# The second convolution channel starts without a seed; one sigmoid, high parts of weights and copies change places

**Profiler page.** The page is one execution under the profiler, slowest core; times in us unless marked ns, Lnnn a source line. Parts: engine busy times, 40 slices in busy tenths (PEclk is TensorE's granted clock), DMA queues, the critical chain, the costliest instruction groups (busy, mean ns, idle before and its releaser), DMA issues.

```text
span 982.7 us, 13229 instructions; the slowest of 8 cores (980.0 to 982.7 us)
## 1 busy us (share of the span) xinstructions
PE 957.5 (97%) x5008; PEld 831.6 (85%) x5008; DVE 693.2 (71%) x923; ACT 467.8 (48%) x640; POOL 656.6 (67%) x540
## 2 busy tenths in 40 slices
PE   8999999999999999999999999999999999999997
PEld 7687888788788788999999999999877998777763
DVE  6986999999999999999797111267620075699851
ACT  7565446446446446653684000332230334777732
POOL 2058889889889889986996555279465257887400
PEclk9999999999999999999999999999999999999999
DMA  9413112112112112136666222122131213557371
GB/s 255 127 25 98 44 43 80 44 43 79 43 44 79 44 43 80 51 101 198 193 194 200 86 65 65 43 65 91 51 108 65 65 43 105 171 175 217 106 237 42
DMA packets 35519, 96.04 MB, mean 98 GB/s; under 512 B 3584, under 2 KB 12416, under 8 KB 35456
## 3 DMA queue, kind: packets, MB, share of 16 engines
q1 hardware_dynamic: 32144, 86.74, 29.2%
q10 hardware_dynamic: 3312, 8.46, 2.4%
HBM read 88.89 MB, written 6.29 MB: 97 GB/s over the span
## 4 chain that ended last, share of the span: by engine, by line
PE 50%; DVE 28%; POOL 10%; issue 7%; ACT 4%; DMA 1%; SPq 0%; DVEq 0%; ACTq 0%; POOLq 0%
PE psum L775 36%; DVE psum L1767 15%; PE psum L964 7%; POOL part L674 5%; PE psum L1094 3%; POOL W_lo L637 2%; POOL W_lo L640 2%; DVE prob L1951 2%; PE psum L796 1%; DVE W_lo L2033 1%; ACT W_hi L1174 1%; DMA W_raw<-in_w 1%; DVE Y L1771 1%; DVE XN L1648 1%; DVE R L1674 1%
## 5 line engine op out<-in xcount | busy, mean ns | idle before, releaser
L775 PE MATMUL psum<-U,W_hi 128*128 128x512 f32 (+1 forms) x1528 | 375.8, 368 | 7.0 <-DVE glu L1746 2.9
L1767 DVE SCALAR_TENSOR_TENSOR psum<-glu,vecs,psum 128x720 f32<-128x720 f32 x351 | 341.4, 973 | 19.7 <-issue 7.5
L775 PEld LDWEIGHTS psum<-U,W_hi 128*128 128x128 f32 x1528 | 275.2, 188 | 50.7 <-DVE glu L1746 4.3
L640 POOL TENSOR_TENSOR W_lo<-W_raw,W_hi 128x256 fp32r<-128x256 f32 x232 | 208.1, 928 | 52.9 <-ACT W_hi L1174 50.3
L674 POOL TENSOR_TENSOR part<-part,prod 128x720 f32<-128x720 f32 x112 | 195.7, 1747 | 50.8 <-ACT prod L1268 39.4
L775 PE MATMUL psum<-U,W_lo 128*128 128x512 f32 (+1 forms) x764 | 217.8, 366 | 0.0
L775 PEld LDWEIGHTS psum<-U,W_lo 128*128 128x128 f32 x764 | 139.9, 188 | 19.9
L637 POOL TENSOR_TENSOR W_lo<-W_raw,W_hi 128x1024 fp32r<-128x1024 f32 x44 | 105.9, 2409 | 46.3 <-ACT W_hi L1174 46.3
L1268 ACT ACTIVATE prod<-glu,vecs 128x720 f32<-128x720 f32 x112 | 97.5, 891 | 44.2 <-POOL part L674 44.2
L775 PE MATMUL psum<-UK,W_hi 128*128 128x352 f32 x480 | 107.6, 324 | 0.7 <-issue 0.6
L775 PE MATMUL psum<-UK,W_lo 128*128 128x352 f32 x368 | 89.2, 324 | 0.0
(11 more groups left out here) (231 smaller groups left out, 1435.8 us busy)
## 6 DMA issues: line engine op xcount, KB each, us to landing
W_raw<-in_w SPq DMA_DIRECT2D x110, 512.0 KB, 3.5
W<-in_w SPq DMA_DIRECT2D x15, 512.0 KB, 4.9
H<-in_w SPq DMA_DIRECT2D x13, 512.0 KB, 5.1
z_dram<-TMP ACTq DMA_DIRECT2D x15, 352.0 KB, 2.6
XF<-in_xT SPq DMA_DIRECT2D x7, 512.0 KB, 10.0
H<-in_xkT SPq DMA_DIRECT2D x8, 352.0 KB, 6.7
H<-z_dram ACTq DMA_DIRECT2D x4, 352.0 KB, 5.5
H<-z_dram SPq DMA_DIRECT2D x4, 352.0 KB, 3.6
```

What stands on the lines that cost most here:

```text
L640: last = pool.tensor_tensor(lo_of(n)[:, j, :], raw_of(n)[:, j, :], hi_of(n)[:, j, :].bitcast(F32), ALU.subtract)
L775: last = pe.matmul(acc[:, to:to + n_cols], w[:, n % PARTS, cols], xs, start=start and j == 0, stop=stop and j == 2)
L1767: dve.scalar_tensor_tensor(out=CONV, in0=src, scalar=vec(V_CW + c * TAPS + j), in1=CONV, op0=ALU.mult, op1=ALU.add).then_inc(conv_step, 1)
```

**Old kernel.**

| quantity | us |
|---|---|
| median of 3 runs | 985.4 |
| the profiled execution, its own time | 984.51 |
| its span, slowest core (0) | 982.7 |
| spans of the 8 cores | 980.0 to 982.7 |
| PE busy | 957.5 (97%) |
| DVE busy | 693.2 (71%) |
| POOL busy | 656.6 (67%) |
| ACT busy | 467.8 (48%) |
| PE busy in 345 to 468 us | 123.00 of 123 |
| PE busy in 512 to 636 us | 124.00 of 124 |

**Reference program.**

```python
def mixer_a(u, w_in, conv_w, conv_b, ln_g, ln_b, w_out):
    a, b, z = jnp.split(u @ w_in, 3, axis=-1)
    glu = a * jax.nn.sigmoid(b)
    y = lax.conv_general_dilated(
        glu, conv_w[:, None, :], window_strides=(1,),
        padding=[(CONV_WIDTH - 1, 0)],          # CONV_WIDTH = 31
        dimension_numbers=('NWC', 'WIO', 'NWC'),
        feature_group_count=CONV_CH)            # CONV_CH = 2048, depthwise
    y = jax.nn.silu(layernorm(y + conv_b, ln_g, ln_b))
    return (y * jax.nn.silu(z)) @ w_out
```

**Change tried.** Channel 1 too starts without a seed and adds `part` ahead of its last step. The sigmoid of channel 2 stands in the iteration of channel 1, behind its z. From channel 3 of the loop on, the seed of the channel before stands behind the second of the loop's two high parts instead of ahead of it; the wait of the first side product follows the new numbering. In the normalization's loop the copies of projection results 2 and 6 move, and one high part stands behind the copy of result 2.

```diff
--- before.py
+++ after.py
@@ -95,6 +95,7 @@
 QUARTERS = 4
 FIRST_PARTS = 2 * (QUARTERS - 1)
 STAT_BEFORE = 2
+UNSEEDED = 2
 AHEAD = 3
 
 
@@ -169,8 +170,8 @@
 Z_AFTER = Z_LAST[TRAIL - STATS_AT:]
 TRAIL_AT = dict(zip((3, 5), Z_AFTER[1:]))
 TRAIL_LOW = dict(zip((CENTERED + 3, CENTERED + 6, CT - 2), Z_AFTER))
-PROJ_AT = {7: 2, 8: 4, 9: 6}
-PROJ_NEXT = {5: 0, 6: 1, 7: 3, 8: 5, 9: 7}
+PROJ_AT = {7: (2,), 8: (4,)}
+PROJ_NEXT = {5: (0,), 6: (1,), 7: (3,), 8: (5, 6), 9: (7,)}
 
 
 BACK_AT = {B_OUTA + 2: (("z", 6),),
@@ -1252,10 +1253,10 @@
 
             def first_product(c):
                 halo(c)
-                if c == 2:
-                    act.wait_ge(conv_step, MAIN)
-                elif c > 2:
-                    act.wait_ge(conv_seed, c - 2)
+                if 2 <= c < 2 + UNSEEDED:
+                    act.wait_ge(conv_step, (c - 1) * MAIN)
+                elif c >= 2 + UNSEEDED:
+                    act.wait_ge(conv_seed, c - 1 - UNSEEDED)
                 act.wait_ge(glu_halo, 2 * (c + 1))
                 act.activation(part[:, c % 2, :], tap(c % 2, 0), ACT.Identity, scale=vec(V_CW + c * TAPS),
                                bias=vec(V_CB + c)).then_inc(part_first, 1)
@@ -1308,21 +1309,24 @@
             act.wait_ge(vecs_s, 16)
             first_product(0)
             side_products(0, *STAGES[0])
+            def sigmoid(c):
+
+                act.wait_ge(gemm_done, AT0["b", c] + 1)
+                act.wait_ge(glu_ready, 2 * c)
+                tables(SIGMOID)
+                act.activation(SIG[:, :], GB, ACT.Sigmoid).then_inc(sig_ready, 1)
+
             for c in range(1, CT):
                 n = AT0["b", c]
-                act.wait_ge(gemm_done, n + 1)
-                if c:
-                    act.wait_ge(glu_ready, 2 * c)
-                tables(SIGMOID)
-                act.activation(SIG[:, :], GB, ACT.Sigmoid).then_inc(sig_ready, 1)
+                if c != 2:
+                    sigmoid(c)
                 weights_hi(n + PARTS)
-                if c:
-                    if c == 1:
-                        side_products(0, *STAGES[1])
-                    side_products(c - 1, *STAGES[2])
-                    if 1 < c < CT - 1:
-                        seed(c - 1)
+                if c == 1:
+                    side_products(0, *STAGES[1])
+                side_products(c - 1, *STAGES[2])
                 weights_hi(n + 1 + PARTS)
+                if UNSEEDED < c < CT - 1:
+                    seed(c - 1)
                 if c == CT - 1:
                     z_out(Z_LAST[0], z_bank(0))
                     seed(c - 1)
@@ -1330,6 +1334,8 @@
                 side_products(c, *STAGES[0])
                 for z in Z_WITH[c]:
                     z_out(z, GZ)
+                if c == 1:
+                    sigmoid(2)
                 if c >= 2:
                     channel_square(c - 2)
                 if c == CT - 1:
@@ -1406,17 +1412,17 @@
             for c in range(CT + BEFORE_HI):
                 if c in TRAIL_AT:
                     z_trail(TRAIL_AT[c])
-                if c in PROJ_AT:
-                    proj_copy(PROJ_AT[c])
+                for m in PROJ_AT.get(c, ()):
+                    proj_copy(m)
+                if c == 7:
+                    weights_hi(Z_LAST[-1] + PARTS)
                 done = c - BEFORE_HI
                 if done >= 0:
                     ln_hi(done)
-                if c in PROJ_NEXT:
-                    proj_copy(PROJ_NEXT[c])
+                for m in PROJ_NEXT.get(c, ()):
+                    proj_copy(m)
                 if c + AHEAD < CT:
                     ln_silu(c + AHEAD)
-                if c == 6:
-                    weights_hi(Z_LAST[-1] + PARTS)
                 if done in LEAD_AT:
                     weights_hi(LEAD_AT[done])
 
@@ -1748,21 +1754,23 @@
             def convolve(c):
                 dve.wait_ge(glu_ready, 2 * (c + 1))
 
-                if c:
-                    dve.wait_ge(conv_seed, c)
+                if c >= UNSEEDED:
+                    dve.wait_ge(conv_seed, c + 1 - UNSEEDED)
                 dve.wait_ge(glu_halo, 2 * (c + 1))
-                done = c * (MAIN - 1) + (1 if c else 0)
+                done = c * (MAIN - 1) + min(c, UNSEEDED)
                 for t in range(MAIN):
                     j = SIDE + t
                     src = tap(c % 2, j)
                     if t:
                         dve.wait_ge(conv_step, done + t)
-                    if c == 0 and t == MAIN - 1:
-                        dve.wait_ge(part_add, SIDE - 1)
-                        dve.tensor_tensor(CONV, CONV, part[:, 0, :], ALU.add).then_inc(conv_step, 1)
-                        dve.wait_ge(conv_step, MAIN)
-                    if c == 0 and t == 0:
-                        dve.tensor_scalar(CONV, src, vec(V_CW + j), None, ALU.mult).then_inc(conv_step, 1)
+                    if c < UNSEEDED and t == MAIN - 1:
+                        dve.wait_ge(part_add, (c + 1) * (SIDE - 1))
+                        dve.tensor_tensor(CONV, CONV, part[:, c, :], ALU.add).then_inc(conv_step, 1)
+                        dve.wait_ge(conv_step, (c + 1) * MAIN)
+                    if c < UNSEEDED and t == 0:
+                        if c:
+                            dve.wait_ge(y_ready, 2 * c)
+                        dve.tensor_scalar(CONV, src, vec(V_CW + c * TAPS + j), None, ALU.mult).then_inc(conv_step, 1)
                     elif t < MAIN - 1:
                         dve.scalar_tensor_tensor(out=CONV, in0=src, scalar=vec(V_CW + c * TAPS + j), in1=CONV,
                                                  op0=ALU.mult, op1=ALU.add).then_inc(conv_step, 1)
```

**Estimate beforehand.** PE was taken to bound the kernel where the change acts; closing its gaps saves 0.9 (sigmoid) + 2.9 (DVE waits) + 0.6 (projection copy) = 4.4 us, so 985.4 - 4.4 = 981.0 us, range 979.3 to 984.3.

**Effect.** The edit hardly moved the run time (-0.48%).

The changed kernel takes 980.6 us against 985.4 us, a ratio of 0.9952 with a 95% interval of 0.9939 to 0.9965. The 981.0 us that were forecast are 0.4 us off. Both medians are over seven runs, of which two each are slow ones (1012 to 1084 us), in which the cores of one die run longer at a lower granted clock; the ratios here leave such runs out, and without them the medians are 985.2 and 980.6 us.

What follows compares the result with a forecast made beforehand.

Steps and rivals of the forecast that it cites:

- PE bounds, and only its gaps can be saved: Convolution stage: PE is busy for nearly all of it, so only its idle gaps can be saved.
- Early sigmoid of channel 2: Convolution, channel 1's iteration: sigmoid starts near 80 us instead of 88.20, so PE's wait of 0.9 us goes.
- Three waits for DVE: Convolution: PE's three waits for DVE to read the a accumulator, 2.9 us together, should close.
- DVE runs 7 us ahead for the rest of the convolution: From channel 1: begins 8 us earlier, pays one more pass of about 1.0 us, keeps about 7 us lead.
- The strongest other way: Later channels' seeds wait behind a high part, holding DVE back 0.5 us in each of 13; about 988 us; no separate chance.
- The copy of result 2 moved forward: Projection: copying result 2 ahead of a high part closes PE's wait of 0.6 us.

**Why the prediction was right.**

The main cause of the 4.8 us is that DVE no longer waits for the first seed, the copy of channel 1's `part` into the accumulator. With this seed alone taken away, PE reached the mean's statistic, its first matmul behind the convolution, 3.37 us earlier than in the kernel before; the whole change brought 4.44 us there. The forecast of 981.0 us came within 0.4 us, but with luck: the gain in the convolution was put 0.6 us too low and a gain of 0.6 us was expected from a projection copy that brought nothing, and these two errors cancelled. Below, "gate" is DVE's multiplication of a channel's a with its sigmoid, which frees the accumulators for PE.

**PE bounds, and only its gaps can be saved: right, with a condition.** PE worked without a pause but for its waits. But it waited for DVE in three places of nearly one microsecond each, at the gates of channels 6, 9 and 12, which means that over the channels the two engines keep nearly the same pace. DVE takes about 24.65 us a channel; PE waits where it has caught up with DVE. After the last such wait, PE's place is given by the gate of channel 12. In seven kernels that differ in this stretch by up to 4.4 us, PE reached the mean's statistic 125.2 us after that gate, even in the one with only the seed taken away, where PE rests there for 0.14 us, too short for the list of waits.

**Early sigmoid of channel 2, 0.9 us: right in effect on the wait, wrong in kind.** The wait closed, but moved alone the sigmoid brought 0.57 us in the convolution, and PE's waits for DVE rose from 2.8 us in three to 3.2 us in four (core 6). The 0.57 us are those by which DVE itself came earlier. What PE saves ahead of a wait for DVE, it waits there again, unless DVE comes earlier too.

**Three waits for DVE, 2.9 us: right in sign, undersized.** Added to the sigmoid they made 3.8 us; the convolution got 4.44 us shorter. What was mis-sized is the price of a wait, which is more than its listed idle time. With one step of DVE left out of the changed kernel, PE listed no wait in the convolution after 60 us, and the stretch took 435.2 us. Against it the kernel before took 4.97 us more, with 3.7 us listed in four waits, and the changed kernel 0.53 us more, with 0.3 us listed in one: each wait cost about 0.3 us beyond what is listed. The kernel with only the sigmoid moved agrees: 4.4 us more, with 3.2 us listed in four. DVE's lead at the gate of channel 12 gives the same gain (4.4 us), and it splits by parts: 3.37 us for the missing seed alone, 0.57 for the sigmoid alone, 0.52 for the seeds behind the high part (the changed kernel with these put back took 0.52 us more). Together 4.46 us.

**DVE runs 7 us ahead for the rest of the convolution: wrong from channel 4 on.** Channel 1 did begin 7.6 us earlier (89.77 us against 97.32, core 6), and the extra pass took 0.92 us. The lead was 6.6 us at the gate of channel 3 and 3.9 us at that of channel 4, because GpSimd had channel 2's part ready only at 117.15 us and DVE waited 2.58 us for the seed. With 7 us all waits for DVE should have closed; one of 0.3 us remained. With one DVE step of 1.0 us left out in channel 10, the stretch lost only 0.53 us more and PE became its own bound. So the loss of the lead cost PE no more than about 0.5 us.

**The strongest other way, seeds behind the high part costing 0.5 us a channel and 988 us in all: did not happen.** The new order gave 0.17 us in each of three channels with a z block instead. With the seeds put back, GpSimd's part is so late in such a channel that DVE starts right behind the seed. With the new order ScalarE hands GpSimd its next high part earlier: on core 6, between 60 and 470 us, GpSimd's waits for high parts were 40.2 us in 18 with the seeds put back and 8.0 us in 7 with the change. In exchange its waits for ScalarE's products rose from 39.4 us in 2 to 72.5 us in 14, so it does not wait less in all, but at other places; that this is what brings the part in time is an inference. The price of 988 us was also mis-added: the move concerns 12 channels and not 13, and the delay was put on top of 981.0 us in full, though it would first have used up the lead that the same prediction gave DVE.

**The copy of result 2 moved forward, 0.6 us: this step failed.** The wait that this copy ended did close, but the gain was nothing: with the copies and the high part back in their old places the kernel took 980.6 us, the same, and the projection stretch 146.87 us against 146.86. PE's 1.2 us of waiting for ACT only changed places, from 0.6 and 0.6 us, for the copies of results 2 and 6, to 0.3 and 0.9 us, for those of results 4 and 7. ACT works without a pause from the copy of result 2 to the last one (after the second copy it rests 0.8 us in either order), PE needs the last of them, and the move reorders work that is all ahead of it: the last copy started 17.57 us after PE's first projection matmul, against 17.62 in the old order. Taking a silu and a high part out of its way, by moving the last copy one iteration earlier, shortened the stretch by 1.1 us. The prediction looked at the one wait with ACT's name and a number on it, and not at the work left in ACT's queue behind it. The Trainium skill states (PSUM — Partial Sum Buffer, section Engine vs sequencer instructions) that ScalarE, VectorE and GpSimd have strict first-in-first-out queues. The trace agrees: in the changed kernel the last copy started only behind the silu and the high part that stand ahead of it, 17.57 us after PE's first projection matmul, while with both behind it it started at 16.6 us.

The Trainium skill also advises (Perfetto Trace Analysis, Identifying Performance Opportunities, Optimization Strategy) to look for the gaps on the engine that is optimized and for what each one waits on. The trace agrees as to where: each gap that the prediction used named the engine that ended it. How much a gap is worth had to be measured: closed alone, the sigmoid's gap of 0.9 us was worth 0.57.

**What to carry to other kernels.**

Where two engines keep nearly the same pace, take the last wait of the faster one and ask when the slower one reaches it. That shift is the gain, up to the point at which the faster engine runs free; an earlier wait that is closed alone comes back in the later ones. Before counting a wait behind an engine with a full queue as closed, sum the work up to the last result that the waiting engine needs; if the change only reorders that work, the gain is zero. And a head start lasts only as far as the next engine that feeds the chain: look at how busy that one is.

**What the runs showed beyond this.**

- A PE wait costs more than its listed idle time. Core 0 of the kernel before shows 0.88 us of idle time ahead of the matmul at 89.28 us. The groups of six matmuls start 1.36 us apart in the undisturbed flow; here they start at 86.88, 89.28 and 90.77, so the two intervals are 3.89 us instead of 2.72: 1.17 us lost for 0.88 listed. PE's matmuls are pipelined and their ends are modelled, so a listed gap is itself an estimate. Likewise the listed 0.3 us left after the change was worth 0.53 us when one DVE step less closed it.
- In the part after the gate stage's statistic the cores of one and the same kernel differ by 1.3 us: 341.7 us on five of the changed kernel's cores, 342.4 us on one, 343.0 us on two. Cores 1 and 5 of the changed kernel list 4.3 us of PE's waits for DVE's `qtok` copies, cores 0 and 4 list 3.2. The kernel before has such cores too: 343.0 us on two. As the time is that of the slowest core, this is an uncertainty of a microsecond that nothing in the change explains; why a core falls to one side or the other is open.
